# A hybrid block with 32 experts: half of the gate and up loads moved from SyncE's DMA queue to ScalarE's

## The diff under test

Slots 0 and 2, the biases and the down halves are issued by SyncE as before. Slots 1 and 3 of the next expert are issued by ScalarE, in its loop over the experts, ahead of that expert's sigmoid, under the same semaphores. The first expert's loads stay on SyncE, and the last expert, which has no successor, comes after ScalarE's loop.

```diff
-            def expert(it, e):
-
-                for s in range(4):
+            def expert(it, e, slots=(0, 2)):
+
+                for s in slots:
                     gate_up(it, e, s)
                 biases(it, e)
                 for h in range(2):
...
-                    with sp.Fori(0, NE) as e:
+                    expert(NE * b, 0, range(4))
+                    with sp.Fori(1, NE) as e:
                         expert(NE * b + e, e)
...
             n = act.value_load(passes[0:1, 0:1], min_val=1, max_val=T // slots)
+            def gate_up(it, e, s):
+                act.wait_ge(S("gu_used"), 4 * it + (s + 1))
+                act.dma_start(gu_slot(s), w_gu[:, bass.ds(e, 1), 4096 * s:4096 * (s + 1)].rearrange("p e x -> p (e x)")).then_inc(S(f"gu_in{s}"), 16)
+
             with act.Fori(0, n) as b:
-                with act.Fori(0, NE) as e:
+                with act.Fori(0, NE - 1) as e:
+                    for s in (1, 3):
+                        gate_up(NE * b + e + 1, e + 1, s)
                     expert(NE * b + e)
+                expert(NE * b + (NE - 1))
```

## What the kernel has to compute

```python
logits = (xt @ router_w + router_b).astype(f32)
top_val, top_idx = lax.top_k(logits, TOP_K)          # 4 of 32
gate = jax.nn.softmax(top_val, axis=-1)
...
gu = xblk @ w_gu[e] + b_gu[e]                        # 1024 x 2048 for each expert
glu, lin = gu[..., ::2], gu[..., 1::2]
glu = jnp.minimum(glu, SWIGLU_LIMIT)
lin = jnp.clip(lin, -SWIGLU_LIMIT, SWIGLU_LIMIT)
h = glu * jax.nn.sigmoid(SWIGLU_ALPHA * glu) * (lin + 1.0)
yb = h @ w_down[e] + b_down[e]                       # 1024 x 1024 for each expert
```

## Baseline

| | |
|---|---|
| time, median of 3 (lowest, highest) | 1607.15 us (1606.45, 1608.86) |
| profiled execution: time, span | 1609.18 us, 1607.2 us |
| TensorE matmul busy | 1480.5 us, 92% of the span |
| VectorE, ScalarE, GpSimd busy | 535.4, 300.3, 171.4 us |
| moved by DMA | 462.08 MB, 287 GB/s over the span |
| chain that ended last | TensorE 50%, DMA 42%, VectorE 4%, ScalarE 2% |
| TensorE idle ahead of gate and up matmuls, for DMA | 31.3 us (slot 3) and 10.0 us (slots 0 to 2) |

### Profiler output for the unedited kernel

The page is one execution under the profiler, slowest core; times in us unless marked ns, Lnnn a source line. Parts: engine busy times, 40 slices in busy tenths (PEclk is TensorE's granted clock), DMA queues, the critical chain, the costliest instruction groups (busy, mean ns, idle before and its releaser), DMA issues.

```text
span 1607.2 us, 23160 instructions
## 1 busy us (share of the span) xinstructions
PE 1480.5 (92%) x9930; PEld 853.3 (53%) x9930; DVE 535.4 (33%) x947; ACT 300.3 (19%) x479; POOL 171.4 (11%) x43
## 2 busy tenths in 40 slices
PE   5798999999999987999999999999999999999996
PEld 5798888989898676433333333333333333333332
DVE  4484672657160343222221122122122122221222
ACT  5365453442120231000000000000000000000001
POOL 4356451000000251000000000000000000000000
PEclk8898999999999988899999999999999999999999
DMA  6444341020102842599999999999999999999993
GB/s 204 132 149 140 106 133 52 29 79 3 53 3 79 313 178 106 207 415 428 427 428 428 427 428 428 428 427 428 427 428 427 428 428 427 428 427 428 428 428 139
DMA packets 78296, 462.08 MB, mean 287 GB/s; under 512 B 5641, under 2 KB 48060, under 8 KB 53533
## 3 DMA queue, kind: packets, MB, share of 16 engines
q1 hardware_dynamic: 78237, 461.20, 70.2%
HBM read 460.13 MB, written 1.05 MB: 287 GB/s over the span
## 4 chain that ended last, share of the span: by engine, by line
PE 50%; DMA 42%; DVE 4%; ACT 2%; issue 1%; SPq 1%; POOL 0%; DVEq 0%; ACTq 0%
DMA scr<-in_w_gate_up 42%; PE ps L924 11%; PE ps L626 5%; PE ps L441 3%; PE ps L442 3%; PE ps L443 3%; PE ps L954 3%; PE ps L568 2%; PE ps L576 2%; PE ps L931 1%; PE ps L467 1%; PE ps L465 1%; DVE scr L1539 1%; SPq L279 1%; PE ps L824 0%
## 5 line engine op out<-in xcount | busy, mean ns | idle before, releaser
L924 PE MATMUL ps<-ring,arena 128*64 128x512 f32 x1536 | 345.6, 597 | 10.0 <-DMA ring<-in_w_gate_up 10.0
L924 PEld LDWEIGHTS ps<-ring,arena 128*64 128x64 f32 x1536 | 107.1, 137 | 231.8 <-issue 197.1
L954 PE MATMUL ps<-scr,arena 128*64 128x512 f32 x1024 | 226.8, 595 | 0.0
L1282 ACT ACTIVATE arena<-arena 128x512 f32<-128x512 f32 x32 | 20.2, 630 | 875.4 <-DVE arena L1715 875.4
L1715 DVE TENSOR_SCALAR arena<-ps 128x512 f32<-128x512 f32 x32 | 22.1, 692 | 442.1 <-PE ps L931 442.1
L954 PEld LDWEIGHTS ps<-scr,arena 128*64 128x64 f32 x1024 | 70.7, 137 | 152.2 <-issue 127.9
L924 PE MATMUL ps<-scr,arena 128*64 128x512 f32 x512 | 116.6, 597 | 31.4 <-DMA scr<-in_w_gate_up 31.3
L441 PE MATMUL ps<-scr_r 128*128 128x256 f32 x448 | 134.3, 300 | 8.3 <-POOL ring_r L1761 8.3
L1761 POOL TENSOR_TENSOR ring_r<-ring,scr_r 128x2048 fp32r<-128x2048 f32 x28 | 128.8, 4606 | 118.3 <-ACT scr_r L1006 118.3
L442 PE MATMUL ps<-scr_r 128*128 128x256 f32 x448 | 130.6, 291 | 0.0
L443 PE MATMUL ps<-scr_r,ring_r 128*128 128x256 f32 x448 | 130.3, 291 | 0.0
(11 more groups left out here) (369 smaller groups left out, 1719.5 us busy)
## 6 DMA issues: line engine op xcount, KB each, us to landing
ring<-in_w_gate_up SPq DMA_DIRECT2D x96, 2048.0 KB, 24.2
scr<-in_w_down SPq DMA_DIRECT2D x64, 2048.0 KB, 20.9
scr<-in_w_gate_up SPq DMA_DIRECT2D x32, 2048.0 KB, 25.9
ring<-in_w_in SPq DMA_DIRECT2D x37, 1024.0 KB, 5.0
ring<-in_proj_a SPq DMA_DIRECT2D x4, 1024.0 KB, 5.7
ring<-in_proj_b SPq DMA_DIRECT2D x2, 2048.0 KB, 8.4
ring<-in_w_out SPq DMA_DIRECT2D x2, 2048.0 KB, 10.2
cst<-in_consts SPq DMA_DIRECT2D x1, 1168.0 KB, 11.7
```

The source lines that it names most:

```text
L924: ins = mm(ps[s, 4 + n % 2, :], xgT[:, par_, k, 64 * q:64 * q + 64], gu_slot(k // 2)[:, 2048 * (k % 2) + 512 * n:2048 * (k % 2) + 512 * (n ...
L954: ins = mm(ps[64 * n:64 * n + 64, 6, :], actT[:, j, 64 * h:64 * h + 64], dn_slot(h)[:, j, 512 * n:512 * (n + 1)], start=h == 0 and j == 0, ...
```

## Forecast, written ahead of the run

DMA was taken to bound the experts (share 1.01, 428 GB/s), their period unchanged; work after the last byte grows from 7.3 to 13.9 us, 6.6 us more, giving 1613 us, range 1601 to 1619.

## Measured

Change in run time: +0.29%.

| | before | after |
|---|---|---|
| median of 20 runs | 1608.95 us | 1614.01 us |
| profiled execution's span | 1607.2 us | 1613.8 us |
| TensorE idle ahead of gate and up, for DMA | 41.3 us | 43.0 us |
| chain that ended last | TensorE 50%, DMA 42% | TensorE 57%, DMA 34% |

The change makes the kernel slower: the ratio of the times is 1.0029, with a 95% interval of 1.0020 to 1.0037. That is 5.1 us by the medians; the two profiled executions lie 6.6 us apart.

What follows compares the result with a forecast made beforehand.

Steps and rivals of the forecast that it cites:

- a toll on every expert: Experiments' rival: each expert under two queues pays, by lower DMA rate or fallen TensorE clock; 23 of 31 pay +3.8 us.
- DMA bounds the experts, and issuing is no limit: Through the experts: engines busy at 1.01, 428 GB/s, 29.74 us an expert; a slot 3 load stands in line 25.9 us.
- The two queues share the engines about equally: DMA engines under the change: SyncE's and ScalarE's queues were taken to get about equal shares.
- Slots 1 and 3 land early, and the wait moves from slot 3 to slot 0: Each expert: two loads of six land early, the other four late, so TensorE waits at slot 0 instead of slot 3.
- The estimate of some 10 us: Loads of slots 1 and 3 on ScalarE's queue: predicted to land some 10 us after their turn.
- ScalarE's sigmoid is not held up, and the issuer does not matter: ScalarE's loop: the sigmoid comes after the load in its order and is not held up; issuing is not the limit.
- DMA is never idle, and the last byte lands at the same time: End of the weight loads: no fewer bytes moved, DMA never idle, so the last byte lands at an unchanged time.
- Slot 0 of the last expert is the last wait; the gap becomes 13.9 us: Kernel's end: after slot 0 lands, three loads (14.9 us) remain; down ends 13.9 us after the last byte, before 7.3.
- The sum: End reckoning after slot 0 lands: TensorE's 11.6 us and 17.2 us against three loads, 14.9 us, giving 13.9 us.
- the predicted 6.6 us: Kernel's end: down ends 13.9 us after the last byte instead of 7.3 us, 6.6 us more.

## Looking back

### Why the prediction was right, and where its steps missed

The main cause: two queues that share the DMA engines change the order in which the loads land, and TensorE has more work left when the last byte lands. The last weight load lands at 1587.95 us with the change and at 1586.48 us without; the last down matmul ends 12.3 us after that instead of 7.2 us (the gap). The two differences, 5.1 and 1.5 us, make up the 6.6 us between the profiled executions; by an estimate, 1.7 of the 5.1 us come from TensorE's clock, which fell after the last wait (below). That it is a loss at the end, and not a toll on every expert, was shown by moving the change in time: with two queues for experts 1 to 23 and one for the last eight the kernel took 1609.7 us (ratio to before 1.0004, 0.9993 to 1.0016), with one queue first and two for the last eight 1615.8 us (1.0045, 1.0029 to 1.0061). The change itself took 1614.0 us against 1609.0 us.

Step by step:

- *DMA bounds the experts, and issuing is no limit.* Held, but for the end. From 1000 to 1300 us the engines were busy at a share of 1.01 and moved 428 GB/s before and after. The Trainium skill says in "DMA: Bandwidth & Descriptors", section "Issuing engines are not separate DMA queues", that issuing from several engines saves the sequencer's time alone. The trace agrees: an issue took 0.33 us on SyncE and 0.34 us on ScalarE, and the rate of that stretch stayed; the order of landing did not, and that cost time.
- *The two queues share the engines about equally.* Held: 53.2% of the engines' time for ScalarE's queue and 47.5% for SyncE's in a stretch where both had loads. The Trainium skill says in "DMA: Bandwidth & Descriptors", section "Queues, rings and completion order", that each DMA engine goes round robin between the queues that have work; these shares agree.
- *Slots 1 and 3 land early, and the wait moves from slot 3 to slot 0.* Held: slot 3 lands 16.7 us after its issue instead of 25.9 us, and all of TensorE's 43.0 us of idle time for gate and up loads stands at the `ring` buffers, none at slot 3. The estimate of some 10 us was short for both: slot 1 took 13.8 us. The wait did not come in every expert: the last two, of 3.42 and 3.46 us, came at 1482.57 and 1543.17 us, with none in the expert between them and none in the last.
- *ScalarE's sigmoid is not held up, and the issuer does not matter.* Held: from the first bias matmul to the first transpose of the activation TensorE took 5.13 us in an expert before and 5.13 and 5.22 us in two experts after, and with all six loads issued from ScalarE the kernel took 1610.4 us (1.0009, 0.9998 to 1.0021).
- *DMA is never idle, and the last byte lands at the same time.* Missed by 1.5 us. The two profiles with slots 1 and 3 on the second queue at the end have the last byte at 1587.95 and 1588.25 us, those with one queue at the end at 1586.48 to 1587.09 us. With the change the DMA engines moved 427 GB/s from 1300 to 1485 us, then 400 GB/s to 1500 us, and from 1507.5 to 1517.5 us 347 GB/s at a busy share of 0.93, where the kernel before moved 427 to 429 GB/s. In that last stretch they seem to have run short of loads: at 1511.25 us fifteen of the 16 shares in which a load comes had landed for each gate and up load of the last expert but two, and its down halves, which wait for TensorE to free their buffers, had gone out at 1509.13 us only. Whether this is what holds the last byte back was not tested: with slot 3 alone on ScalarE the rate of that stretch was 427 GB/s, and the last byte still came 0.8 us later than before.
- *Slot 0 of the last expert is the last wait; the gap becomes 13.9 us.* This step missed in its form and was 1.6 us too large. The last wait was at slot 0 of the expert before. The sum took ScalarE's loads to be done when slot 0 of the last expert lands (1569.80 us), so that three loads remained, 14.9 us. In fact slot 3 was still coming until 1576.00 us, and 18.15 us passed to the last byte. And TensorE, held up by the expert before, took slot 0 at 1572.76 us, 2.96 us after its landing; it then needed 27.5 us to the end, where the sum had 28.8 us. 2.96 and 27.5 less 18.15 is 12.3 us. The two errors, 1.6 us too much in the gap and 1.5 us too little for the last byte, cancel: it is luck that the predicted 6.6 us agree with the profile better than the steps do.

The sum itself was tested on another case. With slot 3 alone on ScalarE it gives a wait at slot 2, 21.05 us of work behind it and two loads (9.9 us) still to land, so 3.9 us more than before; measured were 3.8 us (1.0024, 1.0013 to 1.0035) and the wait at slot 2. By the profile the gap grew by 3.4 us, to 10.6 us, and the last byte came 0.8 us later.

The sum had no term for the fallen clock. After its last wait of 3.46 us in the kernel with the change TensorE was granted 0.73 of its clock of 2.4 GHz to 1545.0 us and 0.67 to 1548.6 us, so part of that stretch at 1.2 GHz, and 16 matmuls took 5.35 us instead of 3.65 us (windows; the granted clock is the last column but two):

```profile
1543.10:1545.00 1.90, 1.83 (x6) 0.58 (x8) 0.00 (x0) 0.00 (x0) 0.00 (x0) 0.73 1.03 440
1545.00:1548.60 3.60, 3.60 (x13) 1.03 (x10) 0.00 (x0) 0.00 (x0) 0.00 (x0) 0.67 1.00 426
```

No DMA wait follows that could take up these 1.7 us: 1.7 us earlier, at 1571.06 us, slot 0 of the last expert (1569.80 us) had landed too. So by an estimate from these rows they are part of the 6.6 us, the gap without them would be 10.6 us, and the 13.9 us of the sum came near to the measured gap also by this luck. The clock is not the whole cause: the same fallen clock earlier in the run cost nothing that the time shows, and with slot 3 alone on ScalarE, where the matmuls' mean was 598 ns (597 ns before, 614 ns with the change), 3.8 us were lost without it. A kernel that holds the clock up through these waits was not tried.

### What to carry to other kernels

Here the loads stood in line for DMA engines that were nearly always busy, and a second queue brought no bytes sooner in sum; it let some loads overtake others, which is a gain only if those that overtake are the ones that are waited for. In such a case read from the timeline which load the consumer waits for last, reckon how many loads still follow it and how much of the consumer's work, and compare these two at the last byte: that difference is what a change of order costs or brings at the end. Here it came once: two queues for the last eight experts cost as much as two queues throughout. To tell such an end effect from a toll on every turn, make the change in the first part of the loop alone and then in the last part alone.

### What the runs showed of the hardware that was not expected

A load lands when the slowest of its 16 shares does, and that share can be far behind. At the end of the kernel before, from 1570 to 1590 us in 40 slices, the engines' busy tenths and rate are:

```profile
DMA  9999999999997642210000000000000000000000
GB/s 426 393 426 426 492 426 393 426 426 459 426 401 336 262 197 98 98 66 33 33 0 33 33 33 33 33 0 33 33 33 33 0 0 0 0 0 0 0 0 0
```

From about 1579 us on, what moves is about a sixteenth of the full rate of 428 GB/s (26.8 GB/s), for some 7 us: fifteen shares of the last load had landed by 1579.67 us, the sixteenth at 1586.48 us. With the change the last share of slot 0's load for the last expert but one stood 8.5 us behind the fifteenth (1534.58 and 1543.12 us). So it is one laggard that TensorE waits for, and the engines' mean busy share of 1.01 doesn't show it. The lag grows through the run: in the kernel before it was 0.1 us for the load that landed at 961.96 us, and 6.8 us for the last.
